# PSUM banks in attention: three for projections, and rope permutations and routing in the score ring

### What is the reference?

```python
h = rms_norm(x, g_mix)
z = h @ w_in                      # q, k, v of A and B, q of M, three gates
o_a = dilated_mixer(partial_rope(q_a) * scale, partial_rope(k_a), v_a)   # (window, dilation): (128,1), (512,4), (2048,16)
o_b = moba_attn(partial_rope(q_b) * scale, partial_rope(k_b), v_b)       # blocks of 256: own, and the top 3 past by q . mean(k)
o_m = memory_attn(q_m * scale, rms_norm(mem, g_mem), w_mkv)
y = sigmoid(g0) * (o_a @ w_pa) + sigmoid(g1) * (o_b @ w_pb) + sigmoid(g2) * (o_m @ w_pm)
x = x + y @ w_o
x = x + square(relu(rms_norm(x, g_mlp) @ w_up)) @ w_down
```

### Which lines change?

Projections in attention take banks 5, 6 and 7 in turn. The perm of a rope group, and the route step of a block-sparse unit, take the next bank of the score ring (0, 1, 2). The work of each engine and its order stay as they are. The steps ahead of attention (first_unit) name their ring and are not touched.

```diff
-    rings = {"S": (0, 1, 2), "O": (3, 4), "P": (5, 6), "G": (7,), ...
+    rings = {"S": (0, 1, 2), "O": (3, 4), "P": (5, 6, 7), "G": (7,), ...
@@
-    def rope_add(p, to="G", tn="tmpB"):
+    def rope_add(p, to="S", tn="tmpB"):
         b, bfree = bank[to].take()
         s = add("perm", bank=b, bfree=bfree, sq=p["sq"], cp=p["cp"])
@@
     def select_steps(l, u):
 
-        b, bfree = bank["G"].take()
+        b, bfree = bank["S"].take()
         add("route", l=l, u=u, bank=b, bfree=bfree)
```

More of the change, by code:

```diff
@@ L198, in plan @@
     bank_left = {}
-    rings = {"S": (0, 1, 2), "O": (3, 4), "P": (5, 6), "G": (7,), "M": (0, 1, 2, 3, 4, 5, 6), "E": (5, 6, 7), "U": (0, 1, 2, 3), "D": (4, 5, 6)}
+    rings = {"S": (0, 1, 2), "O": (3, 4), "P": (5, 6, 7), "G": (7,), "M": (0, 1, 2, 3, 4, 5, 6), "E": (5, 6, 7), "U": (0, 1, 2, 3), "D": (4, 5, 6)}
     bank = {k: Ring(v, bank_left) for k, v in rings.items()}
```

### Where does the old version spend its time?

How to read it: one execution, slowest core, us unless ns; L and a number is a source line. 1 busy time by engine, 2 the same in 40 slices (tenths; PEclk the granted TensorE clock), 3 DMA queues, 4 the chain that set the end, 5 groups by cost and what they waited for, 6 DMA issues and landing times.

```text
span 2245.8 us, 38248 instructions; the slowest of 8 cores (2236.6 to 2245.8 us)
## 1 busy us (share of the span) xinstructions
PE 2093.1 (93%) x12748; PEld 1045.8 (47%) x12748; DVE 1014.0 (45%) x1670; ACT 859.9 (38%) x1573; POOL 659.3 (29%) x583
## 2 busy tenths in 40 slices
PE   4799999899998999999988999979999899999996
PEld 1355666344443444444444566634444344444442
DVE  3645345433534444444575434643344343333337
ACT  3387865422413111111346787642143211111124
POOL 1222222342422333333313223314244223333331
PEclk9899999999999999999998999979999999999998
DMA  8110022544351222222331100144534312212213
GB/s 213 29 32 16 17 34 56 156 81 72 71 112 19 38 41 41 41 42 41 104 97 20 30 16 16 31 146 99 90 61 75 65 34 42 38 38 38 39 19 150
DMA packets 18827, 134.84 MB, mean 60 GB/s; under 512 B 2264, under 2 KB 2264, under 8 KB 10912
## 3 DMA queue, kind: packets, MB, share of 16 engines
q0 software_dynamic: 12672, 85.99, 21.5%
q1 hardware_dynamic: 5968, 46.41, 5.9%
HBM read 201.60 MB, written 16.78 MB: 97 GB/s over the span
## 4 chain that ended last, share of the span: by engine, by line
PE 78%; DVE 8%; issue 5%; POOL 3%; ACT 2%; DMA 2%; DVEq 0%; SPq 0%; ACTq 0%; POOLq 0%
PE ps L1032 19%; PE ps L1041 18%; PE ps L1003 14%; PE ps L870 4%; PE ps L1023 4%; PE ps L1014 4%; PE ps L940 3%; PE ps L897 3%; POOL set L1272 2%; PE ps L981 2%; DVE hT L1133 2%; DMA xT_sb<-xT 1%; PE ps L930 1%; PE ps L845 1%; DVE xT_sb L1239 1%
## 5 line engine op out<-in xcount | busy, mean ns | idle before, releaser
L1239 DVE TENSOR_TENSOR xT_sb<-ps,xT_sb 128x512 f32<-128x512 f32 x576 | 397.2, 691 | 587.9 <-PE ps L1041 463.5
L1032 PE MATMUL ps<-hT,wr 128*128 128x512 bf16 x2048 | 461.7, 381 | 10.8 <-DVE hT L1133 9.1
L1041 PE MATMUL ps<-set,wr 128*128 128x512 bf16 x2048 | 461.1, 380 | 6.0 <-DVE xT_sb L1239 6.0
L1287 POOL TENSOR_TENSOR set<-set 128x512 bf16<-128x512 bf16 x256 | 267.9, 1046 | 641.0 <-ACT set L1114 640.9
L1114 ACT ACTIVATE set<-ps 128x512 bf16<-128x512 f32 x256 | 152.8, 597 | 744.2 <-PE ps L1032 740.8
L1095 ACT ACTIVATE xT_sb<-ps 128x512 bf16<-128x512 f32 (+1 forms) x624 | 322.8, 548 | 132.0 <-PE ps L932 55.7
L1003 PE MATMUL ps<-hT,wr 128*128 128x512 bf16 x1536 | 370.9, 384 | 0.7 <-DMA wr<-wstream 0.6
L1032 PEld LDWEIGHTS ps<-hT,wr 128*128 128x128 bf16 x2048 | 201.0, 98 | 260.0 <-issue 23.3
L1041 PEld LDWEIGHTS ps<-set,wr 128*128 128x128 bf16 x2048 | 200.1, 98 | 250.4 <-issue 11.8
L870 PE MATMUL ps<-hT,wr 128*128 128x512 bf16 x768 | 227.0, 395 | 23.9 <-DVE hT L1133 21.1
L1003 PEld LDWEIGHTS ps<-hT,wr 128*128 128x128 bf16 x1536 | 151.7, 99 | 187.1 <-issue 10.3
(11 more groups left out here) (105 smaller groups left out, 2004.3 us busy)
## 6 DMA issues: line engine op xcount, KB each, us to landing
wr<-wstream POOLq DMA_DIRECT2D x42, 1024.0 KB, 8.4
wr<-wstream POOLq DMA_DIRECT2D x32, 960.0 KB, 8.4
xT_sb<-xT SPq DMA_DIRECT2D x7, 2048.0 KB, 10.4
wr<-wstream POOLq DMA_DIRECT2D x12, 768.0 KB, 8.6
xspill<-xT_sb SPq DMA_DIRECT2D x4, 2048.0 KB, 7.0
xT_sb<-xspill SPq DMA_DIRECT2D x4, 2048.0 KB, 9.6
outT<-xT_sb SPq DMA_DIRECT2D x16, 512.0 KB, 2.8
xT_sb<-xT SPq DMA_DIRECT2D x4, 512.0 KB, 13.8
```

The costliest lines, as they stand in the source:

```text
L1032: m = e.matmul(banks[s["bank"]][:, :], lhsT=wU[:, kc, s["j"] * 128:(s["j"] + 1) * 128], rhs=hT[:, kc, s["tt"] * 512:(s["tt"] + 1) * 512], ...
L1041: m = e.matmul(banks[s["bank"]][:, :], lhsT=wD[:, jj, s["co"] * 128:(s["co"] + 1) * 128], rhs=uT[s["ui"]][:, jj, :], start=jj == 0, stop=j ...
L1239: e.tensor_tensor(out=dst, in0=banks[s["bank"]][:, :], in1=dst, op=ALU.add).then_inc(sem["x"], C.up("x", i))
L1287: e.tensor_tensor(out=uT[s["ui"]][:, s["j"], :], in0=r, in1=r, op=ALU.mult).then_inc(sem["u"], C.up("u", i))
```

### What were the times without the change?

| | |
|---|---|
| time, median of 3 runs | 2248.82 us (lowest 2247.67) |
| profiled execution, its time | 2247.66 us |
| its span, slowest of 8 cores | 2245.8 us (cores 2236.6 to 2245.8) |
| TensorE busy | 2093.1 us, 93% |
| VectorE busy | 1014.0 us, 45% |
| ScalarE busy | 859.9 us, 38% |
| GpSimd busy | 659.3 us, 29% |
| attention of layer 0, 150 to 385 us | TensorE 220.5, ScalarE 172.9, VectorE 114.3, GpSimd 65.6 us busy; granted clock 0.99 |
| attention of layer 1, 1245 to 1480 us | TensorE 221.3, ScalarE 163.7, VectorE 111.0, GpSimd 59.6 us busy; granted clock 0.96 |
| mean ns of one: perm L888 / sinm L1151 / cosm L1144 | 378 / 681 / 690 |
| exponential L1095 / copy L1071 / GpSimd's rope add L1272 | 601 / 596 / 1780 |

### What did the forecast say?

TensorE was taken to bound attention (busy 220.5 of 235 us); per layer 14 + 6 + 2 less 2, about 18 to 20 us, gave +36 us for two layers: 2284 us, 8 times in 10 between 2257 and 2316.

### Did it help?

The edit cost 0.95% of the run time.

The changed kernel takes 2272.07 us (median of 4 runs), against 2250.62 us for the kernel before on the same chip: 21.4 us more. The ratio is 1.0095, with a 95% interval of 1.0079 to 1.0111. So it is slower, by about 1%.

What follows compares the result with a forecast made beforehand.

Steps and rivals of the forecast that it cites:

- slower within 2% as the likeliest case: Whole kernel: forecast +36 us, +1.6%; chances within 2% 0.63, slower by over 2% 0.35, faster by over 2% 0.02.
- the case that it was read from: Attention, perm at 194.55 us: bank held 3.1 us, third score due after 1.8 us, a stall of 1.3 us alone.
- TensorE bounds attention: Attention phases where the change acts: TensorE busy 220.5 of 235 us and hardly waiting.
- The third projection bank removes nothing that the end feels: Projections in attention: none waited for a bank, so a third bank gains nothing.
- A permutation holds its bank about 3.1 us: Score ring: held until the sine product, wanted after 1.8 us; settled stall 2.4 - 1.8 = 0.6 us.
- The cost per layer: Attention, per layer: 24 * 0.6 = 14 us, some 6 more, 2 for the rest, less 2 of perm waits.
- At most 2 us of waits of the permutations for bank 7 go in a layer: Attention, single routing bank: perm waits of 1.9 us seen, so at most about 2 us a layer saved.
- The sum itself: Attention: costs less saved perm waits, about 18 to 20 us a layer; two layers put at +36 us.

### Why was the prediction right, and which terms were off?

The main cause of the measured 21.4 us: in attention a rope permutation (the matmul of L888) now holds a bank of the three-bank ring of the scores until VectorE's sine product has read it, and the third step that takes a bank from that ring after it, a score or a transposed output, stands still on the in-order TensorE until then. In the trace of the changed kernel that is 18.9 us in 24 waits. Three runs show that it is the hold, and in this ring. Moved into the score ring alone, without the third projection bank, the kernel took 2272.56 us, as the whole change. With as many turns of the score ring passed over but no bank held it took 2254.28 us against 2250.74. With the same permutations in the projections' ring, where their banks are held as long, it took 2253.83 us.

The forecast was +36 us (2284 us, range 2257 to 2316) and slower within 2% as the likeliest case. The direction and the mechanism are right; the size is too high by two thirds, and the case that it was read from is not one of those that cost. Step by step:

- TensorE bounds attention, and work ready behind a stalled score makes the stall count. This held: the program gives the other engines the same work, the clock is unchanged (0.973 granted, before and after), and the span grew by the waits.
- The third projection bank removes nothing that the end feels. This held: with and without it, 2272.07 and 2272.56 us. The Trainium skill, Perfetto Trace Analysis, section Matmul Optimizations, advises to leverage all 8 PSUM banks. By these two runs the eighth bank gains nothing at the projections, which waited for no bank; in the scores' ring it gains 16 us (2256.16 us with four banks there). Which ring gets it matters.
- A permutation holds its bank about 3.1 us, settling at 2.4 us as the stalls let VectorE catch up, and a score is back after 1.8 us, so a new wait for the sine product arises. The wait came, and the holds are about as said: the median in attention is 2.9 us in the kernel before and 2.3 us after. The return time was read wrongly for the sample: 1.8 us put together two scores 0.77 us apart from one place and a permutation from another, while in the kernel before the third score behind that permutation (194.55 us) starts at 196.78, 2.2 us later. After the change this permutation holds its bank for 2.08 us, the third score comes after 2.52, and nothing waits. The permutation one group earlier is the one that costs: its bank came free after 2.72 us and was wanted after 1.66, and the score there waited 1.20 us. The Trainium skill, Perfetto Trace Analysis, section Matmuls, says that independent matmul groups should rotate through banks so that their evacuation overlaps the next group's matmuls. The trace agrees as far as each bank is free again when its turn comes: in the same ring the exponential, of 0.6 us, mostly is in time, and the sine product, queued behind other work of VectorE, is not.
- The cost per layer: 14 us for 24 permutations beside block-sparse tiles at 0.6 us each, 6 us for block means, transposed outputs and the routing bias, 2 us for the rest. This was mis-sized, and it is the main term that made +36 out of +21. In the trace only 12 steps a layer wait for a sine product, 9.4 us in all, at 0.79 us each: nine beside block-sparse tiles (7.7 us) and three transposed outputs beside dilated ones (1.7 us). By the starts of the same weight loads, the steps behind a permutation lost 13 us a layer and not 22.
- At most 2 us of waits of the permutations for bank 7 go in a layer. This was too low: 4.9 us a layer went (9.8 us in 12 waits in the kernel before). The count was read from 150 us on, while scores begin at 107.8 us, and the first unit has three of a layer's six such waits.
- The sum itself: its terms, 14 + 6 + 2 - 2, give 20 us a layer and so +40; the forecast took 18.
- Not in the sum was the loss of ring depth for the exponentials. It is small in the time: passing over the turns alone costs about 3 us (0.5 to 5.4). In the changed kernel the scores behind a score lose 11.8 us over both layers, but 6.3 us of it come back at the products with v.

The new waits were priced too high, and the waits that go were priced too low; both push the forecast above the measured time, and the range was wide enough for them.

The hold made short bears on the size. With each permutation issued in the middle of the next projection, the whole change costs 9.8 us beside the kernel before with the same edit (2246.36 against 2236.53 us; 9 by the ratios, interval some 4 to 13) in place of 21.4, with the median hold at 1.2 in place of 2.3 us. Some 3 us of it go to the lost turns, by the run that passed them over, if they cost the same here; the rest is what remains of the hold. Whether the route step, which moved into the score ring too, has a share was not tried alone. In the trace the scores behind a route's bank lose 0.4 us over both layers, so it can be little.

### What carries over to other kernels?

Before a step joins a ring of banks, compare the time from its first write to the end of its last reader with the time in which the ring comes round, not the engine's busy share: VectorE was busy 45% here and still came too late. A slow reader belongs in a bank of its own or in a ring that is asked seldom: the holds cost some 18 us in the score ring (21.4 us less the 3 of the lost turns) and nothing that could be measured in the projections' ring. And where a hold is long because the reader stands behind other work on its engine, issuing its producer earlier shortens it: that alone took 14 us off the kernel before, more than any way of sharing out the banks tried here.

### What was not expected of the hardware?

With four banks in the score ring, scores still waited 11.2 us in 12 waits for the sine product. In the longest of these, of 1.42 us, a permutation's bank was held for 3.54 us, because the sine product stood behind a block mean of 1.21 us, which itself had waited 0.68 us for GpSimd, and a cosine product. The waits recorded on TensorE are also not additive: 18.9 us of new waits for the sine product and 2.9 us more for exponentials, less the 9.8 us of the permutations that went, make 12 us, beside 21 us measured. Smaller waits that grew (a projection behind an exponential 2.4 us, the routing bias and the transposed outputs some 1 us each) bring it to about 17, and with the small ones that shrank it is 14.5. The rest is in no listed wait, and shows only when the starts of the same weight loads are set side by side.
